# A decoder layer on eight cores: which queue carries the small column table

### What is the reference?

```python
sc = jax.nn.silu(c)
mod = sc @ w_ada[l] + b_ada[l]
sh1, sc1, gt1, sh2, sc2, gt2, sh3, sc3, gt3 = jnp.split(mod, N_MOD, axis=-1)
n1 = modulate(rmsnorm(h, g_ffn1[l]), sh1, sc1)      # rmsnorm * (1 + sc1) + sh1
h = h + 0.5 * gt1[:, None, :] * swiglu(n1, w1_ffn1[l], w3_ffn1[l], w2_ffn1[l])
```

### Which lines change?

The DMA of the column table is issued by ScalarE, ahead of its first table load, and no longer by the sync engine, whose first DMA is now the first piece of x. The semaphore and the data are the same.

```diff
@@ sync engine
-            sp_q.dma_start(cols[:], columns).then_inc(small_in, 16)
             for i in range(4):
                 sp_q.dma_start(h[:, 2 * i:2 * i + 2, :], xT[:, 2 * i:2 * i + 2, :]).then_inc(x_in[i], 16)
             sp_q.wait_ge(x_in[1], 16)
@@ ScalarE
             a = nc.scalar
+            a.dma_start(cols[:], columns).then_inc(small_in, 16)
             a.preload_act_table(ACT.Silu)
             act.wait_ge(small_in, 16)
             a.activation(cols[:, C_C:C_C + KD], cols[:, C_C:C_C + KD], ACT.Silu).then_inc(silu_c, 1)
```

### Where does the old version spend its time?

How to read it: one execution, slowest core, us unless ns; L and a number is a source line. 1 busy time by engine, 2 the same in 40 slices (tenths; PEclk the granted TensorE clock), 3 DMA queues, 4 the chain that set the end, 5 groups by cost and what they waited for, 6 DMA issues and landing times.

```text
span 573.6 us, 8177 instructions; the slowest of 8 cores (571.4 to 573.6 us)
## 1 busy us (share of the span) xinstructions
PE 555.5 (97%) x2995; PEld 436.0 (76%) x2995; DVE 314.4 (55%) x484; ACT 171.7 (30%) x229; POOL 31.6 (6%) x43
## 2 busy tenths in 40 slices
PE   3699999999999999999999999999999999999997
PEld 3588888888888888888888888896977897663355
DVE  3799677677677677654122112179957876141111
ACT  5333532232232232232121121345633154420000
POOL 2000000000000000000000000336500000000000
PEclk9599999999999999999999999999999999999999
DMA  7999565977977977944655545208786599999994
GB/s 178 305 332 347 163 219 193 322 237 246 305 236 261 302 239 263 311 157 158 219 185 190 203 159 199 74 0 251 265 239 220 201 323 305 333 339 339 339 339 162
DMA packets 24662, 138.49 MB, mean 241 GB/s; under 512 B 2864, under 2 KB 3120, under 8 KB 12592
## 3 DMA queue, kind: packets, MB, share of 16 engines
q1 hardware_dynamic: 24624, 137.99, 72.3%
HBM read 137.71 MB, written 0.26 MB: 241 GB/s over the span
## 4 chain that ended last, share of the span: by engine, by line
PE 93%; DMA 3%; DVE 2%; issue 1%; ACT 0%; SPq 0%; DVEq 0%; ACTq 0%
PE ps L1162 20%; PE ps L1163 20%; PE ps L1164 20%; PE ps L1346 16%; PE ps L1225 2%; PE ps L1229 2%; PE ps L1224 2%; PE ps L1310 2%; PE ps L1312 2%; PE ps L1311 2%; DMA slab<-ada_head 2%; DMA h<-xT 1%; PE ps L1218 1%; PE ps L1440 1%; DVE nx L905 0%
## 5 line engine op out<-in xcount | busy, mean ns | idle before, releaser
L813 DVE TENSOR_TENSOR w_lo<-raw,w_hi 128x2048 fp32r<-128x2048 f32 x29 | 66.5, 2293 | 115.9 <-ACT w_hi L558 115.9
L1162 PE MATMUL ps<-n_hi,w_hi 128*128 128x512 f32 x312 | 121.4, 389 | 0.0
L1163 PE MATMUL ps<-n_lo,w_hi 128*128 128x512 f32 x312 | 121.4, 389 | 0.0
L1164 PE MATMUL ps<-n_hi,w_lo 128*128 128x512 f32 x296 | 115.1, 389 | 0.0
L558 ACT ACTIVATE w_hi<-raw 128x2048 fp32r<-128x2048 f32 x29 | 55.4, 1911 | 80.8 <-PE ps L1164 80.5
L1162 PE MATMUL ps<-mid,w_hi 128*128 128x512 f32 (+1 forms) x200 | 72.9, 364 | 0.0
L1163 PE MATMUL ps<-mid,w_hi 128*128 128x512 f32 (+1 forms) x200 | 72.7, 364 | 0.0
L1164 PE MATMUL ps<-mid,w_lo 128*128 128x512 f32 (+1 forms) x200 | 72.7, 363 | 0.0
L1162 PEld LDWEIGHTS ps<-n_hi,w_hi 128*128 128x128 f32 x312 | 58.6, 188 | 12.2
L1163 PEld LDWEIGHTS ps<-n_lo,w_hi 128*128 128x128 f32 x312 | 58.6, 188 | 12.0
L773 DVE SCALAR_TENSOR_TENSOR ada_ring<-ada_ring,sc 128x1024 f32<-128x1024 f32 x56 | 66.1, 1220 | 1.2 <-DMA ada_ring<-ada_rest 0.8
(11 more groups left out here) (265 smaller groups left out, 696.6 us busy)
## 6 DMA issues: line engine op xcount, KB each, us to landing
ring<-stream SPq DMA_DIRECT2D x57, 1024.0 KB, 12.1
ada_ring<-ada_rest SPq DMA_DIRECT2D x56, 512.0 KB, 8.2
raw<-up SPq DMA_DIRECT2D x18, 1024.0 KB, 7.7
raw<-down SPq DMA_DIRECT2D x11, 1024.0 KB, 5.1
slab<-ada_head SPq DMA_DIRECT2D x8, 1024.0 KB, 20.1
first_raw<-first_up SPq DMA_DIRECT2D x8, 512.0 KB, 21.0
h<-xT SPq DMA_DIRECT2D x4, 512.0 KB, 8.5
ring<-xv SPq DMA_DIRECT2D x2, 912.0 KB, 4.8
```

What stands on the lines that cost most here:

```text
L813: v.tensor_tensor(w_lo[u % 2][:], raw[u % 2][:], w_hi[u % 2][:].bitcast(F32), ALU.subtract).then_inc(lo_done, 1)
L1162: pe.matmul(dst, whi, xhi, start=first, stop=False, skip_group_check=True)
L1163: pe.matmul(dst, whi, xlo, start=False, stop=False, skip_group_check=True)
L1164: return pe.matmul(dst, wlo, xhi, start=False, stop=last, skip_group_check=True)
```

### How fast was the old version?

| what | value |
|---|---|
| time, median of 3 runs (lowest to highest) | 575.37 us (575.07 to 575.42) |
| time of the profiled execution | 575.17 us |
| its span (slowest core; all cores 571.4 to 573.6) | 573.6 us |
| PE, DVE, ACT busy in the span | 555.5, 314.4, 171.7 us |
| PE busy from 0 to 18.88 us of the span | 8.17 us |
| PE busy from 31.66 to 350 us (318.34 us long) | 318.34 us |
| PE busy from 350 us to the end (223.60 us long) | 219.74 us |
| DMA rate from 1.97 to 10.06 us, and from 10.06 to 18.88 us | 194 and 243 GB/s |
| `cols`: size, issue to landing | 53.5 KB, 3.0 us |
| share of the last-ending chain: PE, DMA | 93%, 3% |

### What did the forecast say?

The prediction took the kernel to be bound by DMA where the change acts. It subtracted a likeliest gain of 0.3 us, from x asked for earlier, from 575.37 us: 575.1 us, range 574.4 to 575.9 us.

### Faster or slower?

Change in run time: +0.49%.

The change made the kernel slower: 578.30 us after, 575.37 us before, ratio 1.0049 with a 95% interval of 1.0036 to 1.0063. Two of the five runs of the kernel after took 606.04 and 631.05 us with one die at a lower clock, and the ratio is over the other runs. The profiled execution took 578.28 us, its slowest core 576.7 us, and the eight cores 573.5 to 576.7 us (571.4 to 573.6 before).

The account below looks back on a forecast made before the run.

Parts of the forecast that it names:

- the size of the table's delay: Landing of the column table, its packets sharing the DMA engines with those of x: landing 1 us later costs nothing.
- by its bytes, 0.28 us: The table's 53.5 KB moved beside x at 194 GB/s: worth 0.28 us, some of which x may give back.
- the 1.2 us of slack: Between the end of the L1184 matmuls and nx: 1.67 us of slack, 1.2 us if slab comes 0.44 us earlier.
- The gain that was forecast: Start of the chain: x asked for 0.44 us earlier, the ceiling; gain 0.15 to 0.44 us, likeliest 0.3 us.
- The way to the other side: Table's packets behind all of x: landing at about 10 us, some 4 us lost, 579 us; chance of slower by over 0.2% 0.08.
- ScalarE's own issue: About 0.4 us ahead of ScalarE's table load, hidden because ScalarE sat idle 1.79 us before silu, waiting for the table.
- the shift at the start: From the first large matmuls TensorE is busy nearly without a gap, so a gain at the start reaches the end almost whole.

### Why was the prediction wrong?

The prediction expected 575.1 us, 0.3 us less than before, since x would be asked for 0.44 us earlier and the table would land early enough all the same. The kernel took 578.30 us, 2.93 us more.

- **Main cause of the result.** The small table landed 6.2 us after its issue instead of 2.3 us (means of the cores), because x was asked for at the same moment and not 0.44 us later. Silu of c, which waits for it, began 3.86 us later, and so did what hangs on it: the copies to `sc`, the squares, the token's norm, the dot products, the first large matmul (2.63 us later), the end (2.93 us later). Two runs show it. With ScalarE issuing the table and x asked for at its old time (1.48 us), the kernel took 574.17 us against 574.49, and silu was on time; with the DMAs of before and silu alone held back to 7.21 us, it took 577.94 us (the kernel before took 574.49 us on the chip of both runs).

- **The step that failed: the size of the table's delay.** The prediction said that sharing the engines might make the table land about 1 us later, which would cost nothing. Measured: 3.9 us. That 1 us was worked out from nothing: the only price that it gave the table was by its bytes, 0.28 us, as a cost to x. The table is 128 short rows, 9 packets for each DMA engine with those that end the transfer, and beside the 4 KB packets of x the landing grew with their number: 3 packets landed in 3.5 us, 9 in 6.2, 12 in 7.9. With a thirteenth of the bytes in as many packets the landing gained 0.7 us only.

- **A nearer estimate.** Had the prediction let every row of the table wait for one packet of x, it would have come close. The 128 rows are 8 for each of 16 engines, and 8 turns of 64 KB / 194 GB/s = 0.34 us are 2.7 us, on top of the 1.9 to 3.0 us that the table took with its head start. That is an estimate of 4.6 to 5.7 us, with a delay above the 1.2 us of slack; 5.2 to 7.2 were measured. That the rows count, and not the bytes, was measured only afterwards.

- **The slack was put in the wrong place, and its size agrees by luck.** The prediction had 1.67 us between the end of the norm's matmuls and nx, 1.2 us if slab came earlier. But VectorE takes its instructions in order, and the dot products stand behind the reciprocal of the norm. On the core that the prediction read they waited 0.98 us for slab, but on five of the eight cores they already began right behind the reciprocal, without such a wait, and in the mean the wait was 0.18 us. The timeline of core 3 of the kernel before:

```profile
9.90 1.15 ACT L532 ACTIVATE squares<-h 128x512 f32<-128x512 f32 x2 [0.98 <-DMA h<-xT]
...
11.26 1.88 ACT L532 ACTIVATE squares<-h 128x512 f32<-128x512 f32 x3 [0.21 <-DMA h<-xT]
...
12.52 0.69 DVE L830 TENSOR_TENSOR squares<-h 128x512 f32<-128x512 f32 x1 [0.33 <-DMA h<-xT]
...
17.66 0.18 DVE L837 RECIPROCAL token_rstd<-token_rstd 128x4 f32<-128x4 f32 x1 [2.44 <-ACT token_rstd L541]
17.83 1.23 DVE L773 SCALAR_TENSOR_TENSOR slab<-slab,sc 128x1024 f32<-128x1024 f32 x1
```

- What slack there was lay mostly further up: the squares waited for x. After the change those waits are gone on every core, and the first large matmul begins 18.0 to 18.1 us after silu in the mean: 25.42 - 7.32 after the change, 25.30 - 7.21 with silu held back, 24.68 - 6.58 with c's columns first, 24.06 - 6.04 with the table behind the first piece of x. Before, it began 22.79 - 3.46 = 19.33 us after silu. By this silu could have come 1.23 us later without loss, at 4.69 us; 1.05 us of this is time up to the norm's root, where the squares waited for x, and 0.18 us the wait for slab. The 2.63 us that the matmul lost are then 3.86 - 1.23; this is no check of its own, since both sides use the same starts, and what bears it is that the 18.1 us hold for silu at 6.04 to 7.32 us. Nor is the 1.23 us a constant of the kernel: with ScalarE issuing the table and x at its old time, silu began at 3.47 us and the matmul at 22.11, which leaves 0.54 us. With the dot products put ahead of the reciprocal the matmul began 17.7 us after silu, so the order on VectorE was worth 0.4 us of the 2.63.

- **The gain that was forecast lay off the path.** The prediction gave 0.15 to 0.44 us to x being asked for earlier. The first slab was asked for at 9.42 us in the mean instead of 9.68, 0.26 us earlier. One pair of profiles is little for this, as the cores of one profile lie up to 1.9 us apart in this; but with x asked for at about 1.5 us three profiles show 9.29 to 9.68, and with x at 1.06 us five show 8.83 to 9.42. After the change the dot products waited for the norm and not for slab, so nothing of it reached the end.

- **The way to the other side was named and held too unlikely.** The prediction described the late table, with 579 us, and the chance of slower was 0.08. It thought of the table standing behind all of x; taking turns was enough for most of that loss. Its price for that case was misread, too: it took 10 us for the landing of all of x, but that is when the second of the four pieces had landed. On the same core of the kernel before, VectorE waited for the fourth until 12.69 us:

```profile
12.69 0.69 DVE L830 TENSOR_TENSOR squares<-h 128x512 f32<-128x512 f32 x1 [0.29 <-DMA h<-xT]
```

A table behind all of x would so have cost some 7 us by the prediction's own way of reckoning (an estimate: 12.7 - 4.1 - 1.2), and not 4.

- **What the queues share.** The Trainium skill says in "DMA: Bandwidth & Descriptors", section "Issuing engines are not separate DMA queues", that the DMAs of all issuing engines run on the same 16 DMA engines and interleave. The runs agree: on ScalarE's queue the table took 2.3 us with x 0.4 us behind it, and 6.2 us with x beside it.

- **Steps that held.** ScalarE's own issue (0.41 us) cost nothing, since it waited 5.59 us for the table behind it. TensorE was busy for all of the window from 31.66 to 350 us, before and after, so the shift at the start was nearly the shift at the end. In all eight profiled executions of this case the time is 551.3 to 552.1 us more than the start of the large matmuls on the latest core. The time follows that core, and not the mean.

### What carries over to other kernels?

A second queue was no fast lane here: a small table that an early step waits for should be asked for first, and the bulk some tenths of a microsecond behind it, whichever queue carries it. Price a small DMA beside a bulk one by its packets for each DMA engine, times the time of one of the bulk's packets as a lower bound (1.3 to 1.7 times that was measured here), and not by its bytes. Slack is read on the engine's own order of instructions: an operand that arrives late matters for all that stands behind its reader in the queue, even where the data don't meet until later.

### What did the runs show that was not expected?

- A start of x earlier or later by 0.42 us moved the landing of the table by 3.8 us (2.3 us with x asked for at 1.48, 6.2 us with x at 1.06, the table issued by ScalarE at 1.06 both times).
- In the sync engine's queue, right behind 512 KB of x, the table landed at 1.50 + 4.5 = 6.0 us of the span; in its own queue, issued at 1.06 beside x, it landed at 7.2 us of the span. Standing in line behind a quarter of x was better than taking turns with all of it.
